# Two gate projections of the matrix memory as one ticket in two column groups of TensorE

**Profiler page.** The page is one execution under the profiler, slowest core; times in us unless marked ns, Lnnn a source line. Parts: engine busy times, 40 slices in busy tenths (PEclk is TensorE's granted clock), DMA queues, the critical chain, the costliest instruction groups (busy, mean ns, idle before and its releaser), DMA issues.

```text
span 1744.7 us, 25840 instructions
## 1 busy us (share of the span) xinstructions
PE 1633.6 (94%) x9098; PEld 1324.5 (76%) x9098; DVE 759.5 (44%) x1408; ACT 327.8 (19%) x852; POOL 216.5 (12%) x283
## 2 busy tenths in 40 slices
PE   6999999999878899999979999999998779999998
PEld 5888885768756778888868888766686567788887
DVE  4444213756547734442134441138564576444411
ACT  1000001434544300000000000023346442000000
POOL 2000000331405300000000000002314152000000
PEclk9999999999889999999989999999998999999999
DMA  8877452311533458785468766332217233787652
GB/s 285 290 260 238 133 154 97 120 55 55 176 95 105 157 169 295 258 272 134 132 203 280 240 212 163 123 131 86 79 33 237 71 109 121 240 284 240 211 159 66
DMA packets 234794, 295.18 MB, mean 169 GB/s; under 512 B 10216, under 2 KB 215320, under 8 KB 230968
## 3 DMA queue, kind: packets, MB, share of 16 engines
q1 hardware_dynamic: 224480, 196.32, 37.1%
q0 software_dynamic: 8608, 95.79, 15.7%
q10 hardware_dynamic: 1592, 1.61, 0.3%
HBM read 287.43 MB, written 73.33 MB: 207 GB/s over the span
## 4 chain that ended last, share of the span: by engine, by line
PE 78%; issue 7%; DVE 3%; POOL 3%; ACT 3%; DVEq 2%; POOLq 2%; DMA 1%; ACTq 1%
PE bank L1771 36%; PE bank L1788 18%; PE bank L1811 7%; PE bank L2193 3%; PE bank L2140 2%; PE bank L1817 2%; PE bank L1965 2%; PE bank L1741 2%; PE bank L1807 1%; POOLq L498 1%; PE bank L2027 1%; POOLq L632 1%; DMA cst<-in_constants 1%; ACT TM L1004 1%; POOL ring L469 0%
## 5 line engine op out<-in xcount | busy, mean ns | idle before, releaser
L1771 PE MATMUL bank<-h_T,ring 128*128 128x264 f32 x2816 | 633.9, 389 | 18.5 <-DVE h_T L1101 18.5
L1771 PEld LDWEIGHTS bank<-h_T,ring 128*128 128x128 f32 x2816 | 539.8, 192 | 113.0 <-DVE h_T L1101 20.5
L1788 PE MATMUL bank<-act_T,ring 128*128 128x264 f32 x1408 | 313.9, 386 | 0.0
L1788 PEld LDWEIGHTS bank<-act_T,ring 128*128 128x128 f32 x1408 | 267.9, 190 | 45.4
L1108 DVE TENSOR_SCALAR sg<-sg 128x264 f32<-128x264 f32 x88 | 26.2, 298 | 347.9 <-ACT sg L710 347.9
L1110 DVE RECIPROCAL sg<-sg 128x264 f32<-128x264 f32 x88 | 158.7, 1803 | 6.5
L1811 PE MATMUL bank<-ring,h_T 128*128 128x256 f32 (+2 forms) x512 | 154.4, 457 | 3.2 <-DVE h_T L1101 3.2
L710 ACT ACTIVATE sg<-bank 128x264 f32<-128x264 f32 x88 | 34.3, 390 | 614.4 <-PE bank L1771 614.4
L2140 PE MATMUL bank<-wuk,TM 128*128 128x288 f32 x512 | 148.8, 438 | 0.0
L1811 PEld LDWEIGHTS bank<-ring,h_T 128*128 128x128 f32 x512 | 97.2, 194 | 50.7 <-issue 37.8
L1121 DVE SCALAR_TENSOR_TENSOR x_T<-bank,x_T 128x264 f32<-128x264 f32 x32 | 13.9, 433 | 259.3 <-PE bank L1788 259.3
(11 more groups left out here) (412 smaller groups left out, 1460.1 us busy)
## 6 DMA issues: line engine op xcount, KB each, us to landing
ring<-in_w_gate SPq DMA_DIRECT2D x44, 1024.0 KB, 7.7
ring<-in_w_up SPq DMA_DIRECT2D x44, 1024.0 KB, 10.0
ring<-in_w_down SPq DMA_DIRECT2D x64, 704.0 KB, 6.3
out_s_swa_k<-in_cache_swa_k POOLq DMA_DIRECT2D x16, 2047.0 KB, 9.6
out_s_swa_v<-in_cache_swa_v POOLq DMA_DIRECT2D x16, 2047.0 KB, 14.9
ring<-in_w_in SPq DMA_DIRECT2D x16, 1024.0 KB, 6.6
ring<-in_w_in SPq DMA_DIRECT2D x16, 512.0 KB, 4.5
ring<-in_w_out SPq DMA_DIRECT2D x8, 1024.0 KB, 7.7
```

Of the source, the lines that this page charges most:

```text
L1771: last = pe.matmul(bank(2 * q + g, P, NT), w[:, g, c, q * P:(q + 1) * P], h_T[:, c, :], start=(c == 0), stop=(c == KC - 1))
L1788: last = pe.matmul(bank(4 + m % 2, P, NT), w[:, c, :], act_T[:, c, :], start=(c == 0), stop=(c == FT - 1))
```

**Starting point.**

| what | value |
|---|---|
| time, median of 3 runs | 1742.39 us (1741.2 to 1743.86) |
| span of the profiled execution | 1744.7 us |
| PE busy | 1633.6 us (94%) |
| DVE, ACT, POOL busy | 759.5, 327.8, 216.5 us |
| L1814, the gate matmuls, both layers | x64, 386 ns median of one |
| L1807, matmuls in four column groups, both layers | x1024, 220 ns median of one |
| PE idle before level 3, layer 1 and layer 2 | 2.18 and 2.18 us, until DVE L1387 |
| PE idle before level 4, layer 1 and layer 2 | 0.70 and 0.70 us, until DVE L1387 |

**Computes.**

```python
(a_cq, a_ckv, a_kr, b_q, b_k, b_v, c_q, c_k, c_v, c_i, c_f, c_o,
 d_q, d_f, d_i, d_g) = jnp.split(h @ lp['w_in'], cuts, axis=-1)      # h: (tokens, 1024)
...
ig = c_i.astype(f32) + lp['c_bi'].astype(f32)                        # (tokens, 4)
lf_c = jax.nn.log_sigmoid(c_f.astype(f32) + lp['c_bf'].astype(f32))  # (tokens, 4)
hc, C1, n1, m1 = _mlstm(qc, kc, vc, ig, lf_c, C0, n0, m0)
```

**Modification.** The list of tickets has one gate ticket per layer in place of two (33 tickets in place of 34, so that every later ticket uses the other of the two banks). In it TensorE computes, for each of the 8 channel blocks, the input gate into partitions 0 to 3 and the forget gate into partitions 32 to 35 of the same bank. ScalarE copies both with two instructions after the one ticket. On TensorE the order was: gate 0, level 3, gate 1, turn_probs, first rows of the next slab, level 4. It is now: both gates, level 3, first rows of the next slab, turn_probs, level 4.

```diff
@@ tickets()
         if n == S_MV:
-            out += [(n, "gate", 0), (n, "gate", 1)]
+            out += [(n, "gate", 0)]
@@ ScalarE, copy_out
                     elif kind == "gate":
-                        dst, src = sg[0:H, i, :], tile[0:H, 0:NT]
+                        for j in range(2):
+                            last = act.copy(sg[0:H, j, :], tile[32 * j:32 * j + H, 0:NT])
+                        last.then_inc(sem("w_in_copied"), 1)
+                        continue
@@ ScalarE, order
-                copy_out(l, tk(S_MV, 2), tk(S_MV, 4))
+                copy_out(l, tk(S_MV, 2), tk(S_MV, 3))
                 memory_gates(l)
                 level_exp(l, 4)
-                copy_out(l, tk(S_MV, 4), tk(S_DI, 0))
+                copy_out(l, tk(S_MV, 3), tk(S_DI, 0))
@@ VectorE, memory_inputs
-                dve.wait_ge(sem("w_in_copied"), l * NTK + tk(S_MV, 4))
+                dve.wait_ge(sem("w_in_copied"), l * NTK + tk(S_MV, 3))
@@ TensorE, project
                         elif kind == "gate":
-                            last = pe.matmul(tile[0:H, 0:NT], W[:, c, GW + i * H:GW + i * H + H], h_T[:, c, :],
-                                             start=(c == 0), stop=(c == KC - 1))
+                            for j in range(2):
+                                last = pe.matmul(tile[32 * j:32 * j + H, 0:NT], W[:, c, GW + j * H:GW + j * H + H], h_T[:, c, :],
+                                                 start=(c == 0), stop=(c == KC - 1))
@@ TensorE, order
                 level(l, 3)
-                project(l, tk(S_MV, 3), tk(S_MV, 4))
+                project(l, tk(S_MV, 3), tk(S_DI, 0))
                 turn_probs(l, 1)
-                project(l, tk(S_MV, 4), tk(S_DI, 0))
                 level(l, 4)
```

**Forecast.** The prediction took TensorE to bound the kernel around the change, except for two waits on VectorE. Two layers at 3.9 us give 7.8 us, less 0.4 us: 1742.4 - 7.4 = 1735.0 us, range 1731.5 to 1739.5 us.

**Outcome.** Run time stayed within half a per cent, down by 0.43%.

| | time before | time of the changed kernel | ratio, 95% interval |
|---|---|---|---|
| this change | 1743.12 us (median of 14) | 1737.49 us (median of 14) | 0.9957 (0.9943 to 0.9971) |

The changed kernel is 0.43% faster, and the interval of the ratio does not hold 1. The two medians lie 5.6 us apart; the ratio, from paired runs, stands for 7.5 us (1743.12 x 0.0043), with an interval of 5.1 to 9.9 us.

What follows compares the result with a forecast made beforehand.

Steps and rivals of the forecast that it cites:

- What bounds the stretch: Around the change: TensorE bounds, except for waits on VectorE of 2.18 us ahead of level 3, 0.70 us ahead of level 4.
- The merged ticket takes 3.8 us: Gate ticket on TensorE: the two column groups overlap, so both gates take about 3.8 us, not 7.4 us.
- Without overlap, 1.5 us of the excess work would be left behind the wait ahead of level 3: If the merged ticket took 7.4 us, the 2.18 us wait would swallow part of the excess, leaving 1.5 us.
- Level 4 moves up by 3.9 us: VectorE's chain through the gates begins when the softmax division ends, so level 4 starts 3.9 us earlier per layer.
- 0.5 to 1 us of wait left ahead of level 4: TensorE, itself ready 4.4 us earlier, would still wait 0.5 to 1 us ahead of level 4.
- All that follows moves up with it: Everything behind level 4 also moves up by 3.9 us per layer, 7.8 us over two layers.
- The rival, half clock carried into the work behind level 3: Low clock kept through the rows ticket and transposes doubles some 5 us: about 1745 us; chance of over 0.2% slower 0.05.
- The sum: Whole kernel: 7.8 us over two layers less 0.4 us for the second copy and small new waits, 7.4 us gained.
- the 7.8 us ahead of the deduction: Gain over two layers at 3.9 us each, before 0.4 us off for the second copy and small new waits.

Runs made afterwards that it cites:

- the two kernels with the slow early gates: Kernel before with both gate tickets ahead of level 3, ratio 0.9970; changed kernel with all input-gate matmuls ahead of the forget gate's, ratio 0.9964.
- the one with the moved copy: Changed kernel with VectorE's memset and copy of the values moved from ahead of level 7's products to behind them; 1734.07 us in a single run.

**Why the prediction was right, and where its steps were off.**

The main cause of the gain is that VectorE gets both gates before it needs them, not that TensorE has less to do. TensorE did 3.7 us less gate work per layer, but with the two gate tickets kept, unoverlapped at 7.28 us, and only moved ahead of level 3, the kernel was still faster: ratio 0.9970 (0.9956 to 0.9984), against 0.9957 (0.9943 to 0.9971) for the change. With the merged ticket put where the second gate had been, so that the work was gone but the gates came no sooner, the ratio was 1.0017 (1.0000 to 1.0033), no gain. The mark below is the start of the ticket of the eight sample tokens ahead of the gates, which stands at the same place of every kernel. In every kernel with early gates level 4 started 17.76 us behind the mark (17.75 to 17.77 over four kernels and both layers); before it was 21.8 us, and with the late merged ticket 22.35 us. In all six kernels and both layers level 4 started 5.17 to 5.19 us behind VectorE's first reading of the gates, wherever the gate work stood and whatever the clock did; that reading came 16.61 us behind the mark before, and 12.59 us after the change (layer 1).

Level 4 does not use the gates. It stands behind them by program order alone: VectorE reads the gates ahead of its step of level 4, and ScalarE computes the logarithm for the forget gate ahead of level 4's exponentials, whose inputs had been ready for 10 us (in layer 1 before: GpSimd's differences before 382.4 us, VectorE's step of level 3 at 388.74 us, the exponentials at 398.75 us). Whether level 4 could be put ahead of the gates on both engines, and what that would give, was not tried.

- **What bounds the stretch.** The prediction said TensorE, but for two waits on VectorE, ahead of level 3 and level 4, that fix when those levels start. That was so: level 3 started 8.90 us behind the mark before and after the change, and both waits were there in the changed kernel too.
- **The merged ticket takes 3.8 us.** It took 3.73 us for 32 records, and 7.28 us when the same 32 ran as two tickets, one gate after the other, 1.95 times as long. The Trainium skill, TensorE: Matmul & The Clock Gate, section on packing small matmuls, says that matmuls in different tiles of the array run concurrently and gives 2.38 times for three column tiles. The trace agrees that they run concurrently; its own figure for two column tiles is 1.95.
- **Without overlap, 1.5 us of the excess work would be left behind the wait ahead of level 3.** This is the step that failed. With the two tickets unoverlapped and both early, level 3 did start 1.3 us later, but level 4 started at the same 17.76 us and nothing of the excess was left. Two things took it in, and this step of the prediction counted neither. TensorE waits ahead of level 4 as well. And level 3, with no idle time ahead of it, ran at full clock: 2.05 us, where it had taken 3.61 and 3.51 us before. The first alone would not have been enough: where level 3 and the first rows of the next slab (the rows ticket) behind it ran partly at half clock, in layer 2 of the changed kernel, only 0.41 us of wait were left for 1.3 us of work. So the overlap is room to spare and not a gain that these times can show.
- **Level 4 moves up by 3.9 us.** It moved by 4.03 and 4.04 us. The argument was that the chain through the gates now starts where the softmax division ends and not where the second gate arrives. The two kernels with another order bear it out: with both tickets early and not merged it moved by 4.03 us, and with the merged ticket late it did not move up at all. The Trainium skill, Perfetto Trace Analysis, section Optimization Strategies, advises to work on the engines that block the critical path when TensorE is idle; here the release came from giving that engine its input sooner.
- **0.5 to 1 us of wait left ahead of level 4.** Missed on both sides: it was 2.05 us in layer 1 and 0.41 us in layer 2. The difference is the clock: in layer 1 level 3 ran at full clock (2.05 us), which only lengthened the wait; in layer 2 level 3 and the rows ticket took 1.7 us more at half clock, which the wait took in. The start of level 4 did not move by either.
- **All that follows moves up with it.** Nearly. From level 4 to the last ticket of the projection the stage took 44.05 us before, and after the change 44.86 us in layer 1 and 43.26 us in layer 2. Level 6 and the rows ticket behind it no longer fell to half clock, which gave back about 1.6 us in each layer. A new wait of 0.71 us ahead of level 7 took part of that, since VectorE's chain through the weights of the matrix memory then ends last. In layer 1 the half clock moved onto level 4 and cost 1.7 us. The stage gained 3.23 and 4.83 us, 8.06 us together. That this is twice the 4.03 us of level 4 is luck: twice 1.6 us given back, twice 0.71 us of new wait and 1.7 us of half clock happen to add up to nothing in this execution. The prediction counted 7.8 us and took 0.4 us off for the second copy and small new waits. The second copy cost nothing, as it ends at 390.0 us and the gates are read at 394.79; the new waits cost 1.4 us.
- **The rival, half clock carried into the work behind level 3.** The stretch at half clock did move, onto level 4 in layer 1 of the profiled execution, but cost 1.7 us once, and not the 5 us per layer that the rival needed. Its price was also set a little high: with TensorE ready 4.4 us sooner and 5 us more work, level 4 would start 0.6 us late, which makes 1743.6 us and not 1745.
- **The sum.** 7.4 us forecast; 5.6 us by the medians (1743.12 to 1737.49), 7.5 us by the ratio. The two profiled spans differ by 6.1 us (1744.7 to 1738.6), less than the 8.06 us that the two changed stages gained. The difference of 2 us arose in code that did not change: 2.2 us lost ahead of the first change, 0.7 us won between the two layers' stages and 0.5 us lost behind the second. The execution's mean granted clock is 0.973 in both. The interval of the ratio, 5.1 to 9.9 us, holds the forecast 7.4 us, but is too wide to tell it from the 7.8 us ahead of the deduction.

**What to carry to other kernels.**

Before counting saved work as saved time, follow the program past the next wait, and the one behind that: work taken out ahead of a wait only lengthens it (2.18 us became 5.84 us with the work gone and the order kept), and work added ahead of it can be free (3.6 us more gate work cost nothing, as 2.2 us of it stood in the wait ahead of level 3 and level 3 then ran at full clock). A merge of two pieces that stood on either side of other work is two changes, less work and an earlier result; test them apart, with the pieces kept and moved, and merged and left. Here the reorder alone has a ratio that the intervals don't tell from that of the merge; in the profiled executions its two stages gained 7.8 us, those of the merge 8.06 us. And ask of each step behind a late input whether it uses that input or only stands behind it in the program.

**What the runs showed of the hardware that was not expected.**

- Order matters for column groups. Interleaved group by group, 32 records of 264 columns took 3.73 us. The same 32, first all of one group, then all of the other, inside one ticket, took 6.40 us; as two tickets with a semaphore between they took 7.28 us. The 0.9 us between the last two lie at the change of group, where eight records start in four pairs, 5 to 6 ns apart, in place of 0.22 us; it looks as if the first four records of the second group ran beside the last four of the first, but the records don't name their group.
- Where the stretches at half clock lie changed with the idle time ahead of level 3, but the place in the program alone does not fix them. Before, they lay over levels 3 and 6 in both layers. With 5.84 us of idle time ahead of level 3, that level took 3.78 us, wholly at half clock. With no idle time ahead of it, in the two kernels with the slow early gates, it took 2.05 us in both layers; the gate ticket ahead of it was longer there too, so the two can't be told apart. With 2.18 us of idle time it took 2.05 us once and 3.3 to 3.6 us five times, in the kernel before, the changed one and the one with the moved copy. The Trainium skill, TensorE: Matmul & The Clock Gate, part 1, names the two states of 1.2 and 2.4 GHz; for the same 16 records the next group starts 1.88 us behind level 3 at full clock and 3.71 us behind it with a granted clock of 0.50, which agrees with such a pair.
- A stretch at half clock ahead of a wait costs nothing: level 3 took 1.2 us more in layer 2 of the changed kernel than in layer 1, its follower 0.5 us more, and level 4 started at the same 17.76 us.
